# A third place in SBUF for the sample keys of the first attention, in a one-core decoder step

### Which function is being tuned?

```python
def dilated_sample(q, k_new, v_new, k_buf, v_buf, rel_bias):
    ...
    for w, d in A_BRANCHES:                      # (128, 1), (512, 4), (2048, 16)
        offs = branch_offsets(w, d)
        idx = wb + j[:, None] - offs[None, :]
        in_buf = (idx < wb)[None, :, :, None, None]
        ...
        kg = jnp.where(in_buf, jnp.take(k_buf, ib, axis=1), jnp.take(k_new, inew, axis=1))
        vg = jnp.where(in_buf, jnp.take(v_buf, ib, axis=1), jnp.take(v_new, inew, axis=1))
        o, lse = gathered_attention(q, kg, vg, rel_bias_for(rel_bias, offs, h), (idx >= 0)[None])
    ...
    return combine_branches(outs, lses)
```

### What was edited?

A third key place, `kcA2`, is allotted behind the other buffers of this attention. Key places are now taken in turn by three; the keys of sample 2 are loaded without a wait for a read, just ahead of the values of sample 2, and each later sample waits for sample b-3. The values of samples 3, 4 and 5 follow in the key places of samples 5, 6 and 7, and those of samples 6 and 7 wait for the values of samples 0 and 1. The bias rows of the last head pair are issued behind these values.

```diff
@@ buffers
         statA = sb("statA", [P, 3, 4], scope=sA1)
+        kcA2 = sb("kcA2", [P, 4, NK], scope=sA1)
...
         def key_place(b):
-            return kcA[:, b % 2]
+            return kcA2[:] if b % 3 == 2 else kcA[:, b % 3]
 
         def value_place(b):
-            if b in (3, 4):
-                flat = kcA[:, b - 3].rearrange("p t n -> p (t n)")[:, 0:1024]
+            if b in (3, 4, 5):
+                flat = key_place(b - 1).rearrange("p t n -> p (t n)")[:, 0:1024]
                 return flat.rearrange("p (k d) -> p k d", k=2)
-            b = b if b < 3 else b - 5
+            b = b if b < 3 else b - 6
             return s0_flat[:, 0] if b == 2 else vcA[:, b]
@@ SyncE
             sp.wait_ge(S("b_o"), 1)
             sp.wait_ge(S("s_out"), 16)
+            keys_a(2)
             values_a(2)
 
             def keys_after(b):
-                sp.wait_ge(S("s_ks"), b - 1)
+                sp.wait_ge(S("s_ks"), b - 2)
                 keys_a(b)
 
-            for p, par in ((2, 0), (2, 1), (3, 0)):
-                k = 2 + 2 * (2 * (p - 2) + par)
-                keys_after(k)
-                keys_after(k + 1)
-                bias_a(p, par)
-            for b in (3, 4):
-                sp.wait_ge(S("s_ks"), b + 4)
+            def values_after_keys(b):
+                sp.wait_ge(S("s_ks"), b + 3)
                 values_a(b)
+
+            keys_after(3)
+            keys_after(4)
+            bias_a(2, 0)
+            keys_after(5)
+            keys_after(6)
+            bias_a(2, 1)
+            keys_after(7)
+            values_after_keys(3)
+            values_after_keys(4)
+            values_after_keys(5)
+            bias_a(3, 0)
             bias_a(3, 1)
-            for b in (5, 6, 7):
-                sp.wait_ge(S("s_vs"), b - 4)
+            for b in (6, 7):
+                sp.wait_ge(S("s_vs"), b - 5)
                 values_a(b)
@@ ScalarE
             def new_key(b):
-                if b >= 2:
-                    act.wait_ge(S("s_ks"), b - 1)
+                if b >= 3:
+                    act.wait_ge(S("s_ks"), b - 2)
```

### What did one profiled run look like?

How to read it: one execution, slowest core, us unless ns; L and a number is a source line. 1 busy time by engine, 2 the same in 40 slices (tenths; PEclk the granted TensorE clock), 3 DMA queues, 4 the chain that set the end, 5 groups by cost and what they waited for, 6 DMA issues and landing times.

```text
span 1501.9 us, 30164 instructions
## 1 busy us (share of the span) xinstructions
PE 1430.2 (95%) x11600; PEld 1347.7 (90%) x11600; DVE 961.4 (64%) x1721; ACT 760.4 (51%) x1365; POOL 654.9 (44%) x568
## 2 busy tenths in 40 slices
PE   7999987999899999999999998999889999999998
PEld 6999964798899999999999797779889999999998
DVE  4045456436787888876551796863567788788564
ACT  5242655436455555554563556662545555555454
POOL 4665774154423323235447477324451332333352
PEclk9999988999999999999999999999999999999999
DMA  5331443323222333212334232122322333232133
GB/s 170 101 99 58 153 153 94 99 88 123 85 90 95 112 99 98 96 53 78 99 96 122 83 95 78 51 78 81 116 90 81 99 113 96 93 109 92 43 93 100
DMA packets 57180, 144.58 MB, mean 96 GB/s; under 512 B 5545, under 2 KB 18373, under 8 KB 56534
## 3 DMA queue, kind: packets, MB, share of 16 engines
q1 hardware_dynamic: 54630, 134.04, 28.3%
q10 hardware_dynamic: 2416, 8.72, 1.6%
HBM read 135.97 MB, written 6.76 MB: 95 GB/s over the span
## 4 chain that ended last, share of the span: by engine, by line
PE 77%; DVE 8%; issue 5%; ACT 4%; DMA 2%; POOL 2%; SPq 0%; ACTq 0%; POOLq 0%; DVEq 0%
PE PS L958 26%; PE PS L1160 21%; PE PS L1178 15%; PE PS L1202 2%; PE PS L1258 2%; PE PS L1081 2%; PE PS L996 1%; PE PS L1059 1%; POOL w_lo L728 1%; PE PS L1068 1%; DVE t_lo L2424 1%; DMA kcA<-in_cache_k 1%; DMA w_raw<-in_w 1%; DVE xn L2395 1%; DVE act_lo L2418 1%
## 5 line engine op out<-in xcount | busy, mean ns | idle before, releaser
L728 POOL TENSOR_TENSOR w_lo<-w_raw,w_hi 128x512 fp32r<-128x512 f32 x220 | 301.7, 1393 | 378.3 <-ACT w_hi L1687 370.0
L958 PE MATMUL PS<-act_hi,w_hi 128*128 128x260 f32 x1248 | 358.8, 287 | 0.6 <-DVE act_lo L2753 0.5
L958 PE MATMUL PS<-act_lo,w_hi 128*128 128x260 f32 x1248 | 352.3, 282 | 0.0
L958 PE MATMUL PS<-act_hi,w_lo 128*128 128x260 f32 x1248 | 352.1, 282 | 0.0
L804 POOL TENSOR_TENSOR v_lo<-v_raw,v_hi 128x512 fp32r<-128x512 f32 x108 | 172.1, 1608 | 395.1 <-ACT v_hi L1846 395.1
L1687 ACT ACTIVATE w_hi<-w_raw 128x1024 fp32r<-128x1024 f32 x142 | 149.7, 1054 | 285.2 <-PE PS L958 221.0
L958 PEld LDWEIGHTS PS<-act_hi,w_hi 128*128 128x128 f32 x1248 | 234.8, 188 | 15.2 <-issue 13.0
L958 PEld LDWEIGHTS PS<-act_lo,w_hi 128*128 128x128 f32 x1248 | 234.9, 188 | 0.3
L958 PEld LDWEIGHTS PS<-act_hi,w_lo 128*128 128x128 f32 x1248 | 235.1, 188 | 0.0
L1178 PE MATMUL PS<-h_hi,w_hi 128*128 128x260 f32 x704 | 200.6, 285 | 5.6 <-POOL w_lo L728 5.6
L1178 PE MATMUL PS<-h_lo,w_hi 128*128 128x260 f32 x704 | 200.8, 285 | 0.0
(11 more groups left out here) (390 smaller groups left out, 3266.7 us busy)
## 6 DMA issues: line engine op xcount, KB each, us to landing
w_raw<-in_w SPq DMA_DIRECT2D x126, 512.0 KB, 3.7
v_raw<-in_w SPq DMA_DIRECT2D x72, 512.0 KB, 3.6
w_raw<-in_w SPq DMA_DIRECT2D x16, 384.0 KB, 3.1
kcA<-in_cache_k SPq DMA_DIRECT2D x8, 512.0 KB, 6.9
biasC<-scratch_rows SPq DMA_DIRECT2D x12, 256.0 KB
vcA<-in_cache_v SPq DMA_DIRECT2D x4, 512.0 KB, 5.4
kcC<-in_pool_k SPq DMA_DIRECT2D x16, 128.0 KB, 2.8
vcC<-in_pool_v SPq DMA_DIRECT2D x16, 128.0 KB, 2.2
```

Of the source, the lines that this page charges most:

```text
L728: ins = pool.tensor_tensor(out[at], t[at], u[at], op)
L958: mm = pe.matmul(PS[:, 2 * place + half, 0:HALF], w[:, s, j * P:(j + 1) * P], r[:, c, cols], start=first and n == 0 and i == 0, stop=last ...
```

### How fast was the old version?

| what | before |
| --- | --- |
| median of 3 runs | 1504.43 us |
| the profiled execution's own time | 1503.8 us |
| span of its trace | 1501.9 us |
| mean granted TensorE clock | 0.984 of full speed |
| TensorE busy | 1430.2 us, 95% of the span |
| VectorE busy | 961.4 us, 64% |
| ScalarE busy | 760.4 us, 51% |
| GpSimd busy | 654.9 us, 44% |
| DMA | 144.58 MB, mean 96 GB/s |
| key loads of the samples, issue to landing | 8 of 512 KB, median 6.9 us |

### What happened to the run time?

New time over old: 0.9974, so close to no change.

The changed kernel takes 1500.51 us, the median of 14 runs (1497.26 to 1502.67), against 1504.20 us for the kernel before (14 runs, 1501.24 to 1507.34). The ratio is 0.9974, with a 95% interval of 0.9965 to 0.9983: faster by 3.7 us, between 2.6 and 5.3.

The account below looks back on a forecast made before the run. Near the change TensorE was taken as the bound, idle for late keys. Savings of 1.5 us (third sample) and 3.6 us (seventh), 5.1 at most, less 1.1 us for VectorE and ScalarE, left 4.0 us: 1500.4 us, range 1498.3 to 1503.6.

Parts of the forecast that it names:

- The early load of the third sample: Third sample's keys, issued at 210.89 instead of 211.84 us ahead of the values, land about 218.5 us, 1.5 us earlier.
- The seventh sample's wait: TensorE's 3.64 us idle before the seventh sample's scores; its keys, loadable after the fourth sample's read, land by 231 us.
- That removes all 3.6 us: Claim that the seventh sample's load, starting near 223.7 us and landing when TensorE asks, ends that whole wait.
- The third place as the source of the gain: Key loads freed from the read two samples before save 1.5 + 3.6 = 5.1 us at most in TensorE's waits.
- the new order as harmless: The changed load order sends one set of values early and bias rows later, still well ahead of use; no cost given.
- The 1.1 us taken back for VectorE and ScalarE: Deduction from the 5.1 us: both engines mostly follow, but latencies of head norms and softmax show in part.

### Why was the prediction right, and where its steps were not?

The forecast was 1500.4 us, in a range of 1498.3 to 1503.6, with 62% for faster by over 0.2%. Measured were 1500.51 us against 1504.20, a ratio of 0.9974 (0.9965 to 0.9983). The total held. But what the prediction gave as the source of the gain did not: the waits for keys fell by 1.0 us where it had them fall by 5.1, and the third place alone brought nothing. That the total came out so near is in good part luck.

**The early load of the third sample: held.** The prediction had it land at about 218.5 us and leave 0.7 us of a wait of 2.23 us. The load landed by 218.4 us, and the scores of that sample started at 218.41 us behind a wait of 0.36 us.

**The seventh sample's wait: gone as forecast.** It was 3.64 us and is 0 in the trace after. Its load took 8.4 us and landed at about 230.8 us, where the prediction had 231; TensorE came to it at 232.36 us, after it had waited 2.37 us for the sixth sample.

**"That removes all 3.6 us": failed as a sum.** The prediction gave every later key load the 7.25 us of the one that it had looked at, and took the only question to be when a load may be issued. It did not ask why that load took 7.25 us. The loads of the sixth and the eighth sample, which had no wait before, came late instead: TensorE waited 2.37 and 2.20 us for them, and the last took 11.71 us from issue to use. The waits for keys fell from 5.9 only to 4.9 us, where the prediction had them fall to 0.7.

**The third place as the source of the gain, the new order as harmless: failed.** The prediction drew the whole gain from loads that may be issued earlier, and put the moved bias rows at nothing ("still well ahead of their use"). With three places and the bias loads left where they stood the kernel took 1504.46 us against 1504.84, ratio 0.9998: no gain at all. The order that the prediction passed over is one of two things that the gain needs.

**What held the keys up: the bias loads.** Between the key loads the kernel loads bias rows, 256 KB each, in a form whose outermost dimension is 2. Such a load keeps about 2 of the 16 DMA engines busy (14.4% of 16) at 53 GB/s; one took 5.8 us from its first packet to its last. A key load issued behind it took 7.25 us in the kernel before and 11.71 us in the changed one. That its parts on those two engines are what is late is inferred; the rows do not tell one engine from another. With the bias loads in 16 parts, and nothing else of the order changed, the kernel before took 1498.57 us instead of 1505.07 (ratio 0.9953), and its wait before the seventh sample fell from 3.64 to 0.34 us. On the changed kernel the same edit gave 1498.57 us too: once the bias loads are wide, the change is worth nothing that can be seen. The page "DMA: Bandwidth & Descriptors" of the Trainium skill, section "Queues, rings and completion order", says that on each engine descriptors are consumed in ring order; by that, the keys' part on an engine that is still at the bias rows has to stand behind them, and the traces agree: issued 3.4 us behind a bias load, the eighth sample's keys took 11.71 us with the narrow form and 4.0 us with the wide one.

**The main cause of the measured 3.7 us** is that the change gives back part of the time that the narrow bias loads cost by holding up the keys behind them: where they are wide, the kernels with and without the change take the same 1498.57 us. It needs both halves of the change: the third place lets a key load be issued one read earlier, and the new order takes the bias loads from ahead of the keys of the fifth and the seventh sample. Neither does it alone. With the new order and two places the kernel took 1503.91 us (ratio 0.9997, 0.9988 to 1.0006), and TensorE waited 4.03 us for the sixth sample's keys; with three places and the old order it took 1504.46 us (0.9998, 0.9987 to 1.0009), and TensorE waited 3.82 us for the seventh's. In the change a key load still stands behind a bias load, but it starts a read earlier, and the longest wait is 2.37 us. That these longest waits are why each half brings nothing is argued, not shown: the waits for keys sum to 4.7 and 4.0 us with the halves, no more than the 4.9 us with both. With the bias loads behind all keys as well, three places took 1495.28 us (0.9943, 0.9929 to 0.9957) and TensorE waited for no keys.

**The 1.1 us taken back for VectorE and ScalarE: near in one pair of traces, not tested by a run.** The kernel after is 3.37 us ahead at the scores of the eighth sample (238.09 against 241.46 us) and 2.23 us ahead where VectorE takes their maximum, first before, then after:

```profile
245.94 0.41 DVE small L2619
```

```profile
243.71 0.41 DVE small L2628
```

So 1.14 us are lost between the two. But the 3.37 us themselves are not the waits of the prediction. The waits for keys before the eighth sample's scores sum to 5.87 and 4.93 us, 0.94 less. Part of the rest goes with the clock: from 220 to 230 us it was granted at 0.83 before and at 1.00 after, where 1.00 is 2.4 GHz throughout (columns as in the header below):

```profile
220.00:230.00 10.00, 9.96 (x74) 6.73 (x76) 4.79 (x15) 5.31 (x16) 8.81 (x12) 0.83 0.46 138
```

```profile
220.00:230.00 10.00, 7.53 (x68) 4.92 (x67) 7.14 (x20) 6.89 (x21) 8.98 (x13) 1.00 0.70 199
```

**What stays open** is how the 3.7 us divide. In the two profiled executions the stretch from the sample states' products to the output projection lasts 80.35 us before (204.35 to 284.70) and 79.28 us after (204.60 to 283.88): 1.07 us less, out of a span difference of 3.1. The same stretch lasts 80.94 us with the new order and two places, 81.20 us with three places and the old order, 76.05 us with three places and the bias loads last, and 74.83 us with the bias loads over 16 engines in the kernel before. From the output projection to the end the kernel before takes 2.3 us more than the kernel after. It spent 28.7 us of that part at 1.2 GHz, the kernel after 25.3 us; at most half of such a difference is lost, 1.7 us, so the clock can explain most of these 2.3 us. Two such stretches, first of the kernel before and then of after (columns as in the first line):

```profile
core 0: us, PE busy (x) PEld busy (x) DVE busy (x) ACT busy (x) POOL busy (x), PEclk, DMA share, GB/s
...
685.00:700.00 15.00, 12.19 (x89) 11.98 (x89) 8.88 (x9) 6.62 (x9) 8.26 (x6) 0.89 0.19 54
935.00:950.00 15.00, 13.32 (x82) 9.80 (x80) 8.25 (x29) 7.11 (x23) 3.06 (x6) 0.77 0.12 46
```

```profile
685.00:700.00 15.00, 12.19 (x100) 11.80 (x99) 10.47 (x10) 7.38 (x10) 8.92 (x6) 1.00 0.18 54
935.00:950.00 15.00, 12.78 (x101) 9.46 (x98) 10.93 (x39) 8.99 (x28) 5.74 (x9) 1.00 0.13 49
```

One pair of traces can't say how much of its difference is such luck; the 3.7 us rest on 14 runs of each kernel, which average over it.

### What carries over to other kernels?

When a load is late, look at what is in flight ahead of it before asking for an earlier issue. A load that keeps only a few DMA engines busy can be cheap by its bytes and dear to the loads issued behind it on the same queue, and its form (the outermost dimension) may be easier to mend than the buffers of its victims; here that gained 6.5 us, further copies of the rows included. The issue-to-landing time of one load is no price for the next one: after a reordering, sum the waits again for every load of the group.

### What did the runs show of the hardware?

- Two 256 KB loads of equal bytes differ in time by their outermost dimension: 5.8 us with 2, 1.7 us with 16 (first packet to last, one load each). A load of 512 KB issued 3.4 us behind the first kind took 11.71 us, behind the second kind 4.0 us.
- The granted clock is part of the spread of the times. Over the 14 runs of the changed kernel its mean lay between 0.980 and 0.986, and 0.001 of 1500 us is 3 us more at 1.2 instead of 2.4 GHz. Within one kernel, over all kernels with a clock for each run, a run with 0.001 less was about 0.8 us longer. The two slowest runs (1502.67 and 1502.47 us) had 0.981 and 0.980, the fastest (1497.26 us) 0.985. Between 250 and 270 us the two profiled executions differ so (before, then after), and the lead of the kernel after shrank from 1.67 us at the first products of the sample values (258.49 against 256.82) to 0.82 us at the output projection (284.70 against 283.88):

```profile
250.00:260.00 10.00, 5.90 (x31) 3.20 (x31) 8.04 (x26) 6.99 (x23) 4.77 (x7) 0.91 0.03 8
260.00:270.00 10.00, 10.00 (x49) 4.30 (x48) 2.32 (x12) 2.93 (x9) 0.00 (x0) 0.75 0.42 131
```

```profile
250.00:260.00 10.00, 8.61 (x31) 3.94 (x29) 6.25 (x20) 4.79 (x18) 2.68 (x4) 0.58 0.06 22
260.00:270.00 10.00, 10.00 (x58) 5.16 (x58) 2.90 (x16) 3.36 (x11) 0.00 (x0) 0.74 0.58 195
```
